# A second fold of the squares on VectorE ahead of the norm's ones-matmul in an eight-core decoder trunk

**Profiler page.** How to read it: one execution, slowest core, us unless ns; L and a number is a source line. 1 busy time by engine, 2 the same in 40 slices (tenths; PEclk the granted TensorE clock), 3 DMA queues, 4 the chain that set the end, 5 groups by cost and what they waited for, 6 DMA issues and landing times.

```text
span 1533.3 us, 23182 instructions; the slowest of 8 cores (1527.9 to 1533.3 us)
## 1 busy us (share of the span) xinstructions
PE 1464.1 (95%) x8210; PEld 759.1 (50%) x8210; DVE 657.8 (43%) x1153; ACT 432.8 (28%) x771; POOL 148.0 (10%) x277
## 2 busy tenths in 40 slices
PE   4899999989999999999998999978999999999997
PEld 1445554545555555555555444444555555555553
DVE  2765556722242224222386466753224222422257
ACT  3523323421101110111242677752110111011143
POOL 1010000110000000000001222220000000000000
PEclk9999999999999999999998999999999999999998
DMA  9334612561222222222103978863222222321224
GB/s 209 92 63 83 110 28 28 53 86 26 37 42 33 35 31 41 35 34 36 28 14 61 143 121 133 127 100 55 40 36 43 34 35 37 42 42 29 41 63 178
DMA packets 64287, 95.97 MB, mean 63 GB/s; under 512 B 17298, under 2 KB 34194, under 8 KB 64146
## 3 DMA queue, kind: packets, MB, share of 16 engines
q0 software_dynamic: 47744, 70.96, 32.0%
q1 hardware_dynamic: 16434, 23.54, 5.4%
HBM read 153.16 MB, written 14.30 MB: 109 GB/s over the span
## 4 chain that ended last, share of the span: by engine, by line
PE 88%; DVE 4%; issue 3%; DMA 2%; ACT 2%; SPq 1%; POOL 0%; DVEq 0%; ACTq 0%; POOLq 0%
PE ps L467 41%; PE ps L447 23%; PE ps L430 11%; PE ps L541 7%; DMA WR<-wp 2%; DVE H L841 2%; PE ps L603 1%; PE ps L568 1%; PE ps L608 1%; PE ps L405 1%; PE ps L523 1%; DMA X<-xT 1%; DVE YST L841 1%; SPq L1115 1%; PE ps L401 0%
## 5 line engine op out<-in xcount | busy, mean ns | idle before, releaser
L467 PE MATMUL ps<-H,WR 128*128 128x448 bf16 (+1 forms) x3520 | 656.3, 348 | 8.5 <-DVE H L841 7.3
L467 PEld LDWEIGHTS ps<-H,WR 128*128 128x128 bf16 x3520 | 341.1, 97 | 322.7 <-issue 17.8
L447 PE MATMUL ps<-SB,WR 128*128 128x448 bf16 (+1 forms) x2080 | 387.4, 347 | 0.7 <-DMA WR<-wp 0.7
L886 DVE TENSOR_TENSOR SB<-SG,ps 128x448 bf16<-128x448 f32 (+1 forms) x220 | 133.8, 608 | 511.3 <-PE ps L467 509.3
L712 ACT ACTIVATE SG<-ps 128x448 f32<-128x448 f32 (+1 forms) x220 | 117.3, 534 | 723.3 <-PE ps L467 723.3
L447 PEld LDWEIGHTS ps<-SB,WR 128*128 128x128 bf16 x2080 | 200.7, 97 | 184.4 <-issue 1.1
L1104 POOL DMA_DIRECT2D WR<-wp x266 | 140.7, 531 | 1297.3 <-PE ps L467 603.4
L872 DVE TENSOR_TENSOR X<-X,ps 128x448 f32<-128x448 f32 (+1 forms) x280 | 167.2, 609 | 162.3 <-PE ps L447 162.0
L430 PE MATMUL ps<-H,WR 128*128 128x448 bf16 (+1 forms) x960 | 192.6, 355 | 8.8 <-DVE H L841 8.4
L430 PEld LDWEIGHTS ps<-H,WR 128*128 128x128 bf16 x960 | 93.1, 97 | 104.2 <-issue 19.9
L682 ACT ACTIVATE SQ<-X 128x448 bf16<-128x448 f32 (+2 forms) x160 | 84.5, 566 | 125.6 <-DVE X L872 95.1
(11 more groups left out here) (92 smaller groups left out, 510.9 us busy)
## 6 DMA issues: line engine op xcount, KB each, us to landing
WR<-wp POOLq DMA_DIRECT2D x234, 256.0 KB, 5.0
X<-xT SPq DMA_DIRECT2D x8, 896.0 KB, 21.3
WR<-wp POOLq DMA_DIRECT2D x32, 224.0 KB, 4.1
yT<-YST SPq DMA_DIRECT2D x4, 1792.0 KB, 6.3
Bscr<-REP SPq DMA_DIRECT2D x16, 192.0 KB, 1.9
X<-xT SPq DMA_DIRECT2D x8, 225.0 KB, 10.7
yT<-YST SPq DMA_DIRECT2D x4, 320.0 KB, 2.8
TB<-Bscr POOLq DMA_DIRECT2D x2, 512.0 KB, 13.7
```

What stands on the lines that cost most here:

```text
L447: mm = e.matmul(ps[:, b, 0:n], lhsT=w[:, k, :], rhs=src[:, k, c0:c1], start=k == 0, stop=k == npl - 1)
L467: mm = e.matmul(ps[:, b, 0:n], lhsT=w[:, k, :], rhs=H[:, k, c0:c1], start=k == 0, stop=k == NCH - 1)
L886: e.tensor_tensor(out=SB[:, jj, c0:c1], in0=SG[:, SG_NO[l, j, ti] % 3, 0:n], in1=ps[:, bank["up", l, j, ti], 0:n], op=ALU.mult).then_inc(* ...
```

**Starting point.**

- time, median of three runs: 1533.54 us
- profiled execution: its time / its span: 1534.85 us / 1533.3 us
- TensorE busy: 1464.1 us (95%)
- VectorE busy: 657.8 us (43%)
- ScalarE busy: 432.8 us (28%)
- ones-matmuls after pair sums (L405): 80
- pair sums (L853): 20
- TensorE waiting for the scaled H of the last tile before attention (L514): 4.3 us, once
- TensorE's granted clock, mean of the span: 0.986

**Computes.**

```python
def rms_norm(x, g):
    xf = x.astype(jnp.float32)
    y = xf * lax.rsqrt(jnp.mean(xf * xf, axis=-1, keepdims=True) + EPS)
    return (y * g.astype(jnp.float32)).astype(x.dtype)

for i in range(DEPTH):
    h = rms_norm(x, g_mix[i])
    # layer 0: conv_mixer, layer 1: sliding-window attention
    x = x + y
    x = x + swiglu(rms_norm(x, g_ffn[i]), w_gate[i], w_up[i], w_down[i])
return rms_norm(x, g_final)
```

**Change tried.** VectorE adds the upper two of the four pair sums onto the lower two, in place, once the first addition is done; TensorE then takes two matmuls with ones in place of four.

```diff
@@ norm_sums (TensorE)
                 pe.wait_ge(*at("square_pair", ni, ti))
-                for k in range(4):
-                    mm = e.matmul(ps[:, b, 0:n], lhsT=ONES[:, :], rhs=sq(ni)[1][:, k, 0:n], start=k == 0, stop=k == 3)
+                for k in range(2):
+                    mm = e.matmul(ps[:, b, 0:n], lhsT=ONES[:, :], rhs=sq(ni)[1][:, k, 0:n], start=k == 0, stop=k == 1)
@@ norm_pairs (VectorE)
             e.tensor_tensor(out=pairs[:, :, 0:n], in0=squares[:, 0:4, 0:n], in1=squares[:, 4:8, 0:n],
+                            op=ALU.add).then_inc(*done("square_half", ni, ti))
+            dve.wait_ge(*at("square_half", ni, ti))
+            e.tensor_tensor(out=pairs[:, 0:2, 0:n], in0=pairs[:, 0:2, 0:n], in1=pairs[:, 2:4, 0:n],
                             op=ALU.add).then_inc(*done("square_pair", ni, ti))
```

**Forecast.** TensorE, busy 95% of the span, was taken to bound the kernel. The terms -1.5 - 0.8 + 0.7 + 1 - 0.6 came to about -1.2 us, so 1532.3 us, with a range of 1529.3 to 1535.0 us.

**Effect.** The kernel needs nearly the same time, 0.28% more.

The changed kernel took 1538.35 us against 1533.55 us, a ratio of 1.0028 with a 95% interval of 1.0017 to 1.0038: 4.3 us slower. The ratio is taken over the fast runs alone, without one run of 1654.14 us in the slow state that stands in the median of the changed kernel, so 4.3 us is less than the difference of the two medians. Measured again in a later session the ratio was 1.0029 (1.0016 to 1.0043).

A forecast was written before the change was run, and what follows sets the result against it.

The forecast's parts named there:

- a slack of 1 us and 0.38 us a tile: Convolution's output projection: sum ends at 263.93, matmuls start at 265.06; four tiles give the full 0.38 us, 1.5 us.
- 0.62 us: VectorE's second addition of 896 elements: about 0.62 us, reckoned as 0.7 us with the wait for the addition before it.
- a tile loses 0.7 - 0.38, about 0.3 us: Tiles where TensorE waits for the pair sum: 0.7 us addition less 0.38 us from two fewer matmuls.
- 0.8 us of gain in layer 0 and nothing in layer 1: Last down projections: layer 0 gains 4 x 0.38 less 0.7, 0.8 us; layer 1, with two such tiles, about nothing.
- Ahead of attention 0.7 us: Last tile's pair sum, key casts and scaling stand in line on VectorE ahead of attention: 0.7 us lost.
- The 0.6 us forecast for the late tiles: Late tiles of the two FFNs and of attention's output: give back some 0.6 us.
- the forecast loss of 1 us: In attention, where TensorE already waits for the pair sum three times: about 1 us lost.

**Why the prediction was wrong.**

The forecast was 1532.3 us, 1.2 us faster. The main cause of the measured 4.3 us loss is that the second addition is not hidden and costs twice what it saves: added without dropping any matmul it made the kernel 7.7 us slower (ratio 1.0050, 1.0036 to 1.0065), while dropping the two matmuls without adding anything made it 3.8 us faster (0.9975, 0.9965 to 0.9985). The difference, 3.9 us, agrees with the 4.3 us within these intervals. On TensorE, in the mean of the eight cores, the waiting grew by 7.0 us, which took back nearly all of the 7.5 us that the 40 dropped matmuls freed, and a lower granted clock cost another 3.7 us.

- **Right: where the pair sum was early, the saving counts in full.** The output projection after the convolution went from 63.58 to 62.05 us, 1.53 us, as forecast from a slack of 1 us and 0.38 us a tile. But it is a gain of that stage only: with the change made in this one norm the kernel took as long as before (ratio 1.0001, 0.9991 to 1.0011), as TensorE was busy at 1.2 GHz for 33.5 us and no longer 26.9.
- **Right: the price of the addition itself.** 627 ns were measured against 0.62 us, and 1.19 us lie between the starts of the two additions, so the sum is ready about 0.7 us later. The Trainium skill's "VectorE: DVE Perf Modes", section "The perf-mode tier table", gives 1224 ns for a bf16 tensor_tensor of 2048 elements; the trace agrees, as the line through its 627 ns for 896 elements and 1085 ns for 1792 comes to 1216 ns there.
- **The step that failed: "a tile loses 0.7 - 0.38, about 0.3 us" where TensorE waits.** It sets the two dropped matmuls, 0.38 us, against an addition that makes the sum 0.7 us later. In the last down projection of layer 1 the waiting tiles lost 0.85 and 0.91 us (12.87 to 13.72 us, 11.51 to 12.42 us between norm sums). The 0.38 us is not on the path there. The path runs from the pair sum (the squares as VectorE has added them up) to ScalarE, which may overwrite the squares only then, through the next tile's four squares (1.98 us), and only behind these to the logarithm (Ln) that ScalarE takes of this tile's norm sum, the root, VectorE's scaling and residual adds, the next squares and the next pair sum. TensorE's matmuls run beside the squares and end first. With the addition in place the three distances sum to 38.70 us with two matmuls and to 38.81 us with four: the saving is worth 0.1 us; without the addition, 37.25 us fall to 36.58.
- **ScalarE's part was shown by releasing it.** With the next squares waiting for the first addition only, the last to read their buffer, the changed kernel took as long as the one before (ratio 1.0002, 0.9993 to 1.0011), though TensorE still waited for the second addition as often. That is some 4 us less than the changed kernel, of which the traces account for 2.7 to 2.9: 1.8 to 2.5 us less idle time of TensorE and 0.3 to 1.1 us less lost to the lower clock. The Trainium skill says in "TensorE: Matmul & The Clock Gate", section "Architectural detail: the array is 16× 32×32, not 1× 128×128", that ScalarE's queue is strictly first in, first out; the trace agrees, with the Ln 1.88 us behind a norm sum that two matmuls of 0.19 us had made.
- **Mis-sized terms.** For the last down projections, 0.8 us of gain in layer 0 and nothing in layer 1 were forecast; they gave 0.18 us of gain and 1.07 us of loss, and the stretch behind the last projection, for which the sum had no term, grew by 0.87 us. Ahead of attention 0.7 us were forecast and 1.24 measured (15.70 to 16.94 us). The addition alone made that stage 0.73 us longer, as forecast; the other half appears only with both, as TensorE, two matmuls a tile faster ahead of it, arrives earlier and waits (5.9 us for the last tile against 4.3). The 0.6 us forecast for the late tiles cannot be told from changes of the clock in their stages.
- **Attention: the waits were right, the stage was not.** TensorE's three waits for the sum grew by 2.0 us (2.3 to 4.3), of which the two matmuls dropped at each, 0.16 us apiece, give back about 1, so that the forecast loss of 1 us is what one sees at those places. But the stage grew by 1.3 to 1.9 us in two profiles, with TensorE at 1.2 GHz for longer: 4.3 and 5.3 us against 2.5, mean of the cores.
- **Clock, left out of the forecast.** The forecast counts every matmul at one price, but TensorE is granted one of two clocks, 2.4 or 1.2 GHz, and it was busy at the lower one for 34.3 us and no longer 26.9 (mean of the eight cores). Half of that difference, 3.7 us, is time lost; with 7.0 us more idle time (46.2 to 53.2 us, from the first projection on) and 7.5 us of matmuls fewer, the balance is 3.3 us longer (1503.8 to 1507.1). Measured again it is 2.9 + 7.7 - 7.5. Why the clock fell was not found. A shift in time does little to it: two matmuls added to each tile of one norm, their result overwritten, moved all later work by 1.5 us and left the mean granted clock at 0.9875, against 0.9883 before and 0.984 in the changed kernel. Nor does it take longer waits: it fell to 0.986 also with the matmuls dropped and nothing added, with 1.4 us more idle time, and with the change in one norm only, with 0.3 us less.

**What to carry to other kernels.**

A saving on the busiest engine counts only in tiles where that engine is what the loop waits for; follow the loop from one tile's sum to the next through every engine, including instructions that merely stand ahead in an in-order queue. When a step is split in two, let those who wait for its input buffer go on at the half that last reads it: here the same two additions were neutral with that one event moved and 0.28% slower without.

**What the runs showed of the hardware that was not expected.**

TensorE's granted clock was lower in every variant, also in stages far from the change. The kernel before averaged 0.9883 over cores and runs; every variant lay below: 0.9875 (all later by 1.5 us), 0.986 (three variants: matmuls dropped without an addition, the change in one norm only, early squares), 0.985 (addition alone) and 0.984 (the change). In the kernel with the change in one norm only, 1.53 us were gained in that stage and attention, whose code was as before, took 1.2 us more, with 7.0 us at 1.2 GHz for 2.5 (mean of the cores). The window of attention in the slowest core shows it for the change, too: its start and end, length, busy time (and instructions) of TensorE's matmuls, weight loads, VectorE, ScalarE and GpSimd, granted clock, DMA share and GB/s. The kernel before:

```profile
849.00:1032.00 183.00, 169.23 (x1204) 85.79 (x1205) 116.88 (x210) 130.09 (x210) 43.40 (x83) 0.97 0.81 124
```

and the changed kernel:

```profile
849.00:1032.00 183.00, 166.49 (x1180) 83.87 (x1181) 117.56 (x211) 129.92 (x208) 42.66 (x81) 0.96 0.80 124
```

The clock fell from 0.97 to 0.96 while TensorE was busy for 2.7 us less, with 24 matmuls fewer in the window. The granted clock is at one of two levels, 1.2 or 2.4 GHz; by its records the window has 13.7 us at the lower one in place of 10.2. Why a change elsewhere does this was not found.
